# Stick-breaking attention: values summed by parts in a fused transformer layer

**Profiler page.** The page is one execution under the profiler, slowest core; times in us unless marked ns, Lnnn a source line. Parts: engine busy times, 40 slices in busy tenths (PEclk is TensorE's granted clock), DMA queues, the critical chain, the costliest instruction groups (busy, mean ns, idle before and its releaser), DMA issues.

```text
span 2003.4 us, 25305 instructions
## 1 busy us (share of the span) xinstructions
PE 1965.0 (98%) x9321; PEld 1618.8 (81%) x9321; DVE 1357.2 (68%) x1833; ACT 897.8 (45%) x1596; POOL 628.6 (31%) x460
## 2 busy tenths in 40 slices
PE   7999999999999999999999999999999999999998
PEld 6888888887887788766788888888888888878887
DVE  7765565559799755688555655568656556579897
ACT  6534434433445434688534344444443343434444
POOL 1354554530002344565221000220646455410001
PEclk9999999999999999999999999999999999999999
DMA  4223223235501113753334322141332222275102
GB/s 158 74 74 95 84 74 96 84 137 194 195 1 63 69 43 107 216 150 97 95 116 136 106 74 63 53 116 39 88 90 77 87 85 74 74 257 174 63 1 85
DMA packets 221251, 198.55 MB, mean 99 GB/s; under 512 B 7708, under 2 KB 172104, under 8 KB 221128
## 3 DMA queue, kind: packets, MB, share of 16 engines
q1 hardware_dynamic: 219952, 194.80, 31.4%
q10 hardware_dynamic: 1176, 2.12, 0.3%
HBM read 157.05 MB, written 39.85 MB: 98 GB/s over the span
## 4 chain that ended last, share of the span: by engine, by line
PE 60%; DVE 5%; ACT 2%; issue 1%; POOL 0%; ACTq 0%; DVEq 0%; POOLq 0%
PE ps L1135 18%; PE ps L1137 18%; PE ps L1136 18%; PE ps L1504 1%; PE ps L1485 1%; DVE wb_lo L2188 1%; DVE rest L2666 1%; PE ps L1471 1%; DVE sr_lo L2188 1%; ACT act_hi L1656 0%; ACT wb_hi L1656 0%; ACT beta L2069 0%; PE ps L1475 0%; PE ps L1622 0%; ACT rest L2053 0%
## 5 line engine op out<-in xcount | busy, mean ns | idle before, releaser
L2188 DVE TENSOR_TENSOR w_lo<-st,w_hi 128x512 fp32r<-128x512 f32 x160 | 175.0, 1095 | 177.8 <-ACT w_hi L1656 177.5
L1135 PE MATMUL ps<-T_hi,w_lo 128*128 128x512 f32 x640 | 249.5, 390 | 0.6 <-issue 0.4
L1137 PE MATMUL ps<-T_hi,w_hi 128*128 128x512 f32 x640 | 249.0, 389 | 0.0
L1136 PE MATMUL ps<-T_lo,w_hi 128*128 128x512 f32 x640 | 249.0, 389 | 0.0
L1135 PE MATMUL ps<-tr_hi,sr_lo 128*128 128x512 f32 x616 | 242.0, 393 | 3.9 <-DVE tr_lo L2188 3.2
L1136 PE MATMUL ps<-tr_lo,sr_hi 128*128 128x512 f32 x616 | 239.9, 389 | 0.0
L1137 PE MATMUL ps<-tr_hi,sr_hi 128*128 128x512 f32 x616 | 239.8, 389 | 0.0
L1135 PE MATMUL ps<-B_hi,w_lo 128*128 128x512 f32 x576 | 226.1, 393 | 3.6 <-DVE B_lo L2188 2.7
L1136 PE MATMUL ps<-B_lo,w_hi 128*128 128x512 f32 x576 | 225.1, 391 | 0.0
L1137 PE MATMUL ps<-B_hi,w_hi 128*128 128x512 f32 x576 | 225.0, 391 | 0.0
L1135 PE MATMUL ps<-act_hi,wb_lo 128*128 128x512 f32 x384 | 152.5, 397 | 2.0 <-DVE wb_lo L2188 1.9
(11 more groups left out here) (328 smaller groups left out, 4309.8 us busy)
## 6 DMA issues: line engine op xcount, KB each, us to landing
gate_raw<-in_ffn_w_gate SPq DMA_DIRECT2D x44, 512.0 KB, 5.3
up_raw<-in_ffn_w_up SPq DMA_DIRECT2D x44, 512.0 KB, 5.2
h_spill<-up_s SPq DMA_DIRECT2D x66, 256.0 KB, 2.0
piece_A<-in_ffn_w_down SPq DMA_DIRECT2D x32, 512.0 KB, 4.4
piece_B<-h_spill SPq DMA_DIRECT2D x32, 512.0 KB, 7.4
wb_raw<-in_w_out SPq DMA_DIRECT2D x16, 512.0 KB, 3.7
wb_raw<-in_mem_w_kv SPq DMA_DIRECT2D x16, 512.0 KB, 3.8
wb_raw<-in_mem_w_q SPq DMA_DIRECT2D x16, 512.0 KB, 3.7
```

Source lines behind the costliest of these rows:

```text
L1135: pe.matmul(to, w_lo, m_hi, start=first, stop=False, skip_group_check=joins)
L1136: pe.matmul(to, w_hi, m_lo, start=False, stop=False, skip_group_check=joins)
L1137: return pe.matmul(to, w_hi, m_hi, start=False, stop=last, skip_group_check=joins)
L2188: return dve.tensor_tensor(to, value, plain(hi), ALU.subtract)
```

**Timings so far.**

| what | before |
| --- | --- |
| median of 3 runs | 2005.06 us (2004.01 to 2005.24) |
| profiled execution, span | 2003.4 us |
| TensorE busy, whole span | 1965.0 us (98%) |
| VectorE / ScalarE / GpSimd busy, whole span | 1357.2 / 897.8 / 628.6 us |
| busy in 836 to 966 us, TensorE / VectorE / ScalarE / GpSimd | 117.1 / 107.1 / 107.3 / 78.2 us |
| TensorE's granted clock, 836 to 966 us / 966 to 990 us | 1.00 / 0.93 |

**Task.**

```python
D_MODEL = 1024; SEQ = 1024; SB_HEADS = 8; SB_HEAD_DIM = 64; Q_BLOCK = 128
# layer: x += 0.5*SwiGLU_1(rms(x)); x += mixer(rms(x)); x += cross_attention(rms(x), rms(mem));
#        x += 0.5*SwiGLU_2(rms(x)); y = rms_final(x)

def stick_breaking_attention(q, k, v):
    """A[t,s] = beta[t,s] * prod_{s<j<t} (1 - beta[t,j]), s < t."""
    for i in range(S // Q_BLOCK):
        ...
        z = jnp.einsum("bhqd,bhkd->bhqk", q_blk, k_pre).astype(jnp.float32) * scale
        strict = k_pos[None, :] < q_pos[:, None]
        log_rest = jnp.where(strict, jax.nn.log_sigmoid(-z), 0.0)
        suffix = lax.cumsum(log_rest, axis=3, reverse=True) - log_rest
        a = jnp.where(strict, jnp.exp(jax.nn.log_sigmoid(z) + suffix), 0.0)
        outs.append(jnp.einsum("bhqk,bhkd->bhqd", a.astype(v.dtype), v_pre))
```

**Patch.** TensorE no longer adds the mask. ScalarE takes sigmoid(z) only. GpSimd sets `beta` to 0 on and above the diagonal and makes `rest = 1 - beta`. The scan adds `beta` at each step and starts from 0, so that it gives the sums of weights from the right, S[s] = rest[s] * S[s+1] + beta[s]. These sums are turned and multiplied with `v_diff[s] = v[s] - v[s-1]`, which equals the weighted sum of v. A copy from SBUF to SBUF shifts v down by one row, and GpSimd subtracts it in eight pieces, one behind each of its first eight tiles. All copies to `aT` go to ScalarE, the turns use three PSUM banks instead of two, `beta` and `rest` have four buffers each (five and three before), and the load of the other half of x moves from ScalarE's queue to SyncE's. In cross-attention one semaphore takes the place of two.

```diff
-        rest, aT = r4["rest"], r4["aT"]
-        BETAS = 5
-        beta = [*(r3["beta"][:, n, :] for n in range(4)), beta_last[:]]
+        aT, v_diff = r4["aT"], r3["v_diff"]
+        BETAS = RESTS = 4
+        beta = [*(r4["beta"][:, n, :] for n in range(3)), beta_last[:]]
+        rest = [*(rest_early[:, n, :] for n in range(2)), *(rest_late[:, n, :] for n in range(2))]
...
-        STILL_BANK = a_bank[A_PROJ + 4]
-        TURN_BANKS = [b for b in (4, 5, 6) if b != STILL_BANK]
-        assert STILL_BANK != 7
+        TURN_BANKS = (4, 5, 6)
 
         def turns(m):
             i = tile_at(m)[1]
-            return [(turns_before[m] + n, TURN_BANKS[(turns_before[m] + n) % 2], 4 * n, min(4 * n + 4, i + 1))
+            return [(turns_before[m] + n, TURN_BANKS[(turns_before[m] + n) % 3], 4 * n, min(4 * n + 4, i + 1))
                     for n in range(i // 4 + 1)]
...
             stack_load(2)
             stack_load(3)
+            sp.wait_ge(a_free, A_PROJ)
+            sp.wait_ge(s_pads, 4)
+            sp.dma_start(v_diff[1:P, :, :], v_all[0:P - 1, :, :]).then_inc(s_shift, 16)
+            sp.dma_start(v_diff[0:1, 1:TC, :], v_all[P - 1:P, 0:TC - 1, :]).then_inc(s_shift, 16)
             sp.dma_start(xT[:, :, tok(1)], x_spill.rearrange("(c p) t -> p c t", p=P)[:, :, tok(1)]
                          ).then_inc(s_x_in[HT], 16)
+            sp.wait_ge(s_vdiff, TC)
+            for n in range(HT):
+                sp.dma_start(xT[:, 2 * n:2 * n + 2, tok(0)],
+                             x_spill.rearrange("(c p) t -> p c t", p=P)[:, 2 * n:2 * n + 2, tok(0)]
+                             ).then_inc(s_x_in[n], 16)
             for h in range(4, HEADS):
...
+            pool.wait_ge(p1_done, q_product(NQ - 1, 5))
+            pool.memset(v_diff[0:1, 0, :], 0.0).then_inc(s_pads, 1)
...
-                pool.wait_ge(s_sig, 2 * (m + 1))
-                pool.wait_ge(s_scan, m + 1)
-                pool.tensor_tensor(beta[m % BETAS][:, 0:n - 1], beta[m % BETAS][:, 0:n - 1], rest[:, m % 3, 1:n],
-                                   ALU.mult).then_inc(s_a, 1)
+                b = beta[m % BETAS]
+                pool.wait_ge(s_sig, m + 1)
+                pool.affine_select(out=b[:, n - P:n], in_=b[:, n - P:n], compare_op=ALU.is_gt, fill=0.0, base=0,
+                                   pattern=[[-1, P]], channel_multiplier=1).then_inc(s_mask_rest, 1)
+                if m == 2:
+                    for slot in range(2):
+                        pool.wait_ge(s_spill[slot], 64 * NQ)
+                if m >= RESTS:
+                    pool.wait_ge(s_aT_ps, turns_before[m - RESTS + 1])
+                pool.wait_ge(s_mask_rest, 2 * m + 1)
+                pool.tensor_scalar(rest[m % RESTS][:, 0:n], b[:, 0:n], -1.0, 1.0, ALU.mult,
+                                   ALU.add).then_inc(s_mask_rest, 1)
+                if m < TC:
+                    if m == 0:
+                        pool.wait_ge(s_shift, 32)
+                    pool.tensor_tensor(v_diff[:, m, :], v_all[:, m, :], v_diff[:, m, :],
+                                       ALU.subtract).then_inc(s_vdiff, 1)
...
                     z = ps[:, z_bank[m][0] + lo // HALF, 0:keys.stop - lo]
                     pe.matmul(z, queries, k_lo2[slot][:, g, keys], start=True, stop=False)
-                    if keys.stop == n:
-                        pe.matmul(ps[:, z_bank[m][0] + lo // HALF, i * P - lo:n - lo], ident_r, neg,
-                                  start=False, stop=False)
                     mm = pe.matmul(z, queries, k_hi2[slot][:, g, keys], start=False, stop=True)
                 mm.then_inc(s_z, 1)
 
             def turn(m):
 
-                pe.wait_ge(s_a, m + 1)
+                pe.wait_ge(s_scan, m + 1)
                 for nth, bank, first, end in turns(m):
-                    if nth >= 2:
-                        pe.wait_ge(*turned(nth - 2))
+                    if nth >= 3:
+                        pe.wait_ge(s_aT, nth - 2)
                     for j in range(first, end):
                         mm = pe.transpose(ps[:, bank, (j - first) * P:(j - first + 1) * P],
-                                          beta[m % BETAS][:, j * P:(j + 1) * P], ident[:])
+                                          rest[m % RESTS][:, j * P:(j + 1) * P], ident[:])
                     mm.then_inc(s_aT_ps, 1)
...
+                n = 2 * b + 2
                 if part == 0:
-                    pe.wait_ge(s_aT, copied(4 * w + 3, False))
-                    if b >= 2:
-                        pe.wait_ge(s_aT_dve, copied(4 * w + 3, True))
+                    pe.wait_ge(s_vdiff, n)
+                    pe.wait_ge(s_aT, turns_before[4 * w + 4])
                     if w:
                         pe.wait_ge(s_o_free, w)
-                n = 2 * b + 2
                 for j in range(part * n // 2, (part + 1) * n // 2):
                     lo = P if j == n - 1 else 0
                     for g in range(2):
                         o = ps[64 * g:64 * (g + 1), 7, (w % 2) * 2 * P:(w % 2 + 1) * 2 * P]
-                        mm = pe.matmul(o[:, lo:], v_all[:, j, hp * P + 64 * g:hp * P + 64 * (g + 1)],
+                        mm = pe.matmul(o[:, lo:], v_diff[:, j, hp * P + 64 * g:hp * P + 64 * (g + 1)],
                                        aT[:, AT_FIRST[b] + g * n + j, lo:], start=j == 0, stop=j == n - 1)
...
-                    if s >= 3:
-                        act.wait_ge(s_a, s - 2)
-                    act.activation(rest[:, s % 3, 0:n], z, ACT.Sigmoid, scale=-SB_SCALE).then_inc(s_sig, 1)
+                    if s < NG:
+                        act.wait_ge(s_pl, 2 * (s + 1))
+                    if s >= BETAS:
+                        act.wait_ge(s_scan, s - BETAS + 1)
+                    act.activation(beta[s % BETAS][:, 0:n], z, ACT.Sigmoid, scale=SB_SCALE).then_inc(s_sig, 1)
                 m = s - TURN_LAG
                 if 0 <= m < M:
                     for nth, bank, first, end in turns(m):
-                        if by_dve(m, first):
-                            continue
                         act.wait_ge(s_aT_ps, nth + 1)
                         if m >= 8:
                             act.wait_ge(s_o, m // 4 - 1)
                         copy(aT_part(aT, m, first, end),
...
-                if s < M:
-                    if s < NG:
-                        act.wait_ge(s_pl, 2 * (s + 1))
-                    if s >= BETAS:
-                        act.wait_ge(s_aT_ps, turns_before[s - BETAS + 1])
-                    act.activation(beta[s % BETAS][:, 0:n], z, ACT.Sigmoid, scale=SB_SCALE).then_inc(s_sig, 1)
...
-                    if w == W - 1:
-                        for n in range(HT):
-                            act.dma_start(xT[:, 2 * n:2 * n + 2, tok(0)],
-                                          x_spill.rearrange("(c p) t -> p c t", p=P)[:, 2 * n:2 * n + 2, tok(0)]
-                                          ).then_inc(s_x_in[n], 16)
...
-                r = rest[:, m % 3, 0:n]
-                dve.wait_ge(s_sig, 2 * m + 1)
-                dve.tensor_tensor_scan(r[:, ::-1], r[:, ::-1], ps[:, STILL_BANK, 0:1].broadcast_to([P, n]), 1.0,
-                                       ALU.mult, ALU.bypass).then_inc(s_scan, 1)
+                r, b = rest[m % RESTS][:, 0:n], beta[m % BETAS][:, 0:n]
+                dve.wait_ge(s_mask_rest, 2 * (m + 1))
+                dve.tensor_tensor_scan(r[:, ::-1], r[:, ::-1], b[:, ::-1], 0.0, ALU.mult, ALU.add).then_inc(s_scan, 1)
```

More of the change, by code:

```diff
@@ L139, in layer_program @@
         a_lo_t = [at(124, "act_lo0", [P, DC, HALF], F32R), at(156, "act_lo1", [P, DC, HALF], F32R)]
-        ident_r = at(68, "ident_r", [P, 2 * P], F32R)[:, 0:P]
-        neg = at(69, "neg", [P, 2 * P], F32R)[:, 0:P]
         r1 = laid(70,
@@ L154, in layer_program @@
         r3 = laid(204,
-                    [("beta", [P, 4, SEQ], F32)],
+                    [("v_diff", [P, TC, HALF], F32)],
                     [("mk_hi", [P, DC, MEM], F32R), ("mk_lo", [P, DC, MEM], F32R)])
         r4 = laid(32,
-                    [("rest", [P, 3, SEQ], F32),
+                    [("beta", [P, 3, SEQ], F32),
                      ("aT", [P, AT_BLOCKS, 2 * P], F32)],
@@ L207, in layer_program @@
         beta_last = at(102, "beta_last", [P, SEQ])
+        rest_early = at(180, "rest_early", [P, 2, SEQ])
+        rest_late = at(172, "rest_late", [P, 2, SEQ])
         sb("arena", [P, ARENA * 256])
@@ L494, in layer_program @@
         s_stack = [[sem(f"s_stack{n}{g}") for g in range(2)] for n in range(2)]
[L495 to L498, removed]
+        s_z, s_sig, s_mask_rest, s_scan = sem("s_z"), sem("s_sig"), sem("s_mask_rest"), sem("s_scan")
+        s_shift, s_vdiff = sem("s_shift"), sem("s_vdiff")
+        s_aT_ps, s_aT = sem("s_aT_ps"), sem("s_aT")
         s_o, s_o_hi, s_o_free = sem("s_o"), sem("s_o_hi"), sem("s_o_free")
@@ L508, in layer_program @@
             sem("s_memT_ps"), sem("s_memT_tmp"), sem("s_memT_hi"), sem("s_memT"))
```

(31 more changed lines are left out.)

**Effect.** Slower: a run takes 6.8% more time than it did.

The kernel took 2138.57 us (median of 4 runs, 2137.20 to 2146.21) against 2004.76 us for the kernel before on the same chip: 1.0676 times as long, 95% interval 1.0659 to 1.0693, or 133.8 us more. The profiled execution has a span of 2135.5 us.

A forecast was written before the change was run, and what follows sets the result against it. The stick-breaking stage was taken as nearly bound by TensorE, a four-engine chain just behind. Its end 3 to 18 us later, plus 1 to 4 us of clock, gave about +12 us: 2017 us, range 2003 to 2038.

The forecast's parts named there:

- the start decides: Stick-breaking stage, tile 0: GpSimd waits for the shifted v before touching tile 1; about 287 of 288 blocks must follow.
- How long the wait is: Copy shifting v: issued at 851.7 us, landing near 866, like the equally large x load that took 15.2 us.
- How fast the stage runs behind the wait: Stick-breaking stage after the landing: 0.36 to 0.41 us a block, 103 to 118 us, ending at 969 to 984.
- The terms on GpSimd's work: GpSimd in the stage: loses products (62.3 us for 52 of 64), gains masks, complements, subtractions, 80 to 120 us.
- The clock: TensorE, idle during the wait, may lose some clock: 1 to 4 us.
- The strongest way to the other side: Shift lands within 7 us of issue, stage runs at 0.34 us a block, ends near 957; kernel takes 1996 us.
- the removed work: Stage: 64 mask matmuls (about 5 us by estimate), half the sigmoids (43.3 us for one set), 24 VectorE copies to ScalarE.

**Why the prediction was wrong: right wait, wrong length, and a stage that takes turns.**

The cause of the outcome, stated outright: the kernel became 133.8 us slower (2004.76 to 2138.57 us) for two reasons, and the larger is one DMA. The copy that shifts v by one row moves 127 rows, and it took until 945 us, 93 us after its issue, with the DMA engines at a share of 0.07 and 25 GB/s while every compute engine stood still; cut into 112 and 15 rows it cost 76.0 us less. The smaller is that the scan now reads two SBUF operands and takes turns with GpSimd: with its second operand in PSUM the kernel without the copy took 20.4 us less. The parts, by the runs:

| step | time | part |
| --- | --- | --- |
| the kernel after the change | 2138.57 us | |
| copy in parts of 112 and 15 rows | 2062.59 us | 76.0 us: the copy on few DMA engines |
| copy and its wait left out | 2031.59 us | 31.0 us: a wait for 2 MB at the head of the stage at all |
| and the scan's second operand from PSUM, with two turn banks | 2011.23 us | 20.4 us: scan and GpSimd taking turns |
| the kernel before | 2004.39 us | 6.8 us: not traced further |

**Where the time would be lost.** The prediction said that the start decides: GpSimd waits at its first tile for the shifted v, and everything behind it stands. This was right. With the copy and its wait left out the kernel took 107.0 us less (2031.59 us). Two of its terms came out otherwise: the copy landed 79 us later than forecast (945 for 866 us), and the stage behind it took 156 us where 103 to 118 were forecast.

**How long the wait is: the step that failed.** The prediction gave the copy the landing time of a load of the same size in the kernel before, 15.2 us, and so a landing at 866 us. Equal bytes were taken for equal time. That load filled 128 rows, this copy 127, and the traffic shows the difference: 25 GB/s at a share of 0.07, which is one engine of sixteen. With the rows cut into 112 and 15 the same bytes arrived 18 us after the issue of the first part (851.77 to 869.75 us), close to the 15.2 us and to the forecast landing. The Trainium skill, page "DMA: Bandwidth & Descriptors", section "Why a DMA increments its semaphore by 16 and not by 1", says that the number of engines is the largest k up to 16 that divides the outermost sizes of both sides, and that 127 partitions get one; the trace agrees with its 0.07. The number of rows stood in the diff, as `v_diff[1:P]`, and did not enter the prediction.

**How fast the stage runs behind the wait: the second step that failed.** The prediction priced the stage by VectorE's own time, 0.35 us for a block of 128 keys, and put it at 0.36 to 0.41 us with contention. This step alone would have upset the forecast: with the copy in two parts the landing came as forecast within 4 us, and the kernel still took 2062.59 us, where 2017 us, and 2038 at most, were predicted. Between the second tile and the last scan the kernel took 155.2 us for 287 blocks, 0.54 us. The engines' own busy times do not explain it, since none was near its limit: TensorE 114.86 of 157 us, VectorE 101.26, ScalarE 78.83, GpSimd 112.77. The loss is between two engines. A complement of 1024 keys takes 1.05 us alone and 2.56 us when a scan has begun 0.4 us before it, and the next scan waits for it. With the scan's second operand back in PSUM, GpSimd's code untouched, the mean complement of 1024 keys fell from 2181 to 1050 ns and the kernel from 2031.59 to 2011.23 us, while taking away the third turn bank alone left 2032.17 us. The run with the operand in PSUM also replaced the scan's addition by a bypass, which was not tried alone. But a scan of 1024 keys that GpSimd did not delay took 2.36 us with the addition and 2.27 us with the bypass from PSUM, so operation and operand by themselves are worth about 0.1 us of a large tile, where a large tile took 0.9 us less in all (3.0 to 2.1 us).

**The terms on GpSimd's work.** The prediction put the masks, complements and subtractions at 80 to 120 us. By the groups of the kernel after they show 31.0, 74.1 and 10.2 us, 115.3 us. With the scan's second operand in PSUM the masks and complements show 18.8 and 43.2 us. So the range held, but some 43 us of the 115.3 were not work but waiting, counted as busy.

**The clock.** The prediction allowed 1 to 4 us for a slower TensorE behind the wait. The granted clock was 0.50, the lower of the two levels (1.2 GHz), all through the hole, and 0.87 in the stage behind it. But the stage is hardly slower for the hole: without any wait it still took 153.8 us, against 155.2 us, so the lower clock that the hole leaves behind costs at most some 1.4 us there. The clock was low without the hole, too: 0.89 in the stage of the kernel without the copy, 0.95 with the scan's operand in PSUM, 1.00 before the change. How much of the 20.4 us comes by way of this clock is not shown.

**The strongest way to the other side** was a landing within 7 us and 0.34 us a block, for 1996 us. Neither came: even with no copy and no taking of turns the kernel took 2011.23 us, 6.8 us above the kernel before. So whatever the removed work (64 mask matmuls, half of the sigmoids, 24 copies on VectorE) was worth, the added work cost more. Why those 6.8 us remain stays open. GpSimd's two steps now stand ahead of the scan, which waited 44.0 us for them in that run and 14.4 us for ScalarE in the kernel before, but no run took that part alone.

**What to carry to other kernels.**

Before pricing a DMA by another of the same size, compare the row counts of both: here 127 rows ran at 25 GB/s, and cutting them into 112 and 15 took 76.0 us off the kernel. When a change gives a VectorE instruction a second SBUF operand while GpSimd is at work beside it, do not take the larger of the two engines' times for that stretch; here the turns cost 20.4 us though neither engine was full. Their sum is the careful value, as an estimate that no run tests: with the scan's operand in PSUM the scans took 84.8 us and GpSimd's masks, complements and subtractions 70.3, together 155.1 us, and the stage that takes turns lasted 153.8 to 155.2 us. And where a busy time grows on an engine whose code did not change, compare the shortest and the longest instance of one form (0.94 and 2.72 us here for 896 keys) before calling it work.

**What the runs showed of the hardware that was not expected.**

- A DMA that runs on one engine also holds its issuing queue: the next issue, of 14 KB, took 80.15 us on SyncE, and the load of x behind it was issued 78 us later (932.75 us; 854.47 us with the copy in parts, where no issue of the copies took over 1.00 us).
- Waiting for the other engine is recorded as busy time, on either side: complements of 896 keys lasted 0.94 or 2.72 us, and scans of 1024 keys 2.36 us when undelayed and up to 3.35 us (at 958.78 us, 0.07 us behind the start of one of GpSimd's subtractions). The page of the profile gives VectorE and GpSimd no idle time for it.
- GpSimd's complement of 1024 keys (one input) takes 1.05 us undelayed, where its product of 1023 keys (another operation, two inputs) took 2.00 us in the kernel before.
